# A two-layer diffusion backbone: token-mix steps in another order, the backward scan on GpSimd, the last norm cut up

**Profiler page.** One profiled execution on the slowest core, in us unless ns is written; L12 is line 12 of the kernel. 1 busy time (PEld: TensorE's weight loads), 2 busy tenths in 40 slices (PEclk: granted clock), 3 DMA queues, 4 the chain that ended last, 5 costly groups with the idle time before them and its releaser, 6 DMA issues.

```text
span 2431.8 us, 41057 instructions; the slowest of 8 cores (2420.0 to 2431.8 us)
## 1 busy us (share of the span) xinstructions
PE 2026.5 (83%) x14778; PEld 1003.3 (41%) x14778; DVE 1213.2 (50%) x2096; ACT 1110.8 (46%) x1370; POOL 160.7 (7%) x179
## 2 busy tenths in 40 slices
PE   0677777999986799998996877679999779999996
PEld 0233333555543355544552432235555334444443
DVE  1454556222234666664665664551223346566667
ACT  2433344889985311111225433459999741111114
POOL 1010122000000000000000011220000000000000
PEclk9888888999998899998998988889999989999998
DMA  9512203240042244444100032030000503222004
GB/s 180 144 33 59 35 18 63 37 61 12 1 71 35 42 70 70 70 63 77 18 10 0 27 74 35 18 64 2 2 1 2 87 1 51 37 35 38 16 1 139
DMA packets 85952, 109.41 MB, mean 45 GB/s; under 512 B 8128, under 2 KB 62912, under 8 KB 85504
## 3 DMA queue, kind: packets, MB, share of 16 engines
q0 software_dynamic: 67968, 71.05, 19.9%
q1 hardware_dynamic: 17792, 35.75, 4.6%
HBM read 169.18 MB, written 8.39 MB: 73 GB/s over the span
## 4 chain that ended last, share of the span: by engine, by line
PE 67%; ACT 11%; DVE 8%; issue 7%; DMA 6%; SPq 1%; POOL 0%; DVEq 0%; ACTq 0%; POOLq 0%
PE psS L515 49%; PE psO L515 7%; PE psT L515 6%; ACT PT L866 6%; PE psO L795 3%; DMA Wvu<-w_in_ext 2%; DVE X L473 2%; ACT sqn L866 2%; DMA rope<-ropeR 1%; DVE tmp L1100 1%; DVE t L1071 1%; ACT eg L866 1%; DVE tmpn L1100 1%; DMA wadaB<-w_ada 1%; SPq L1522 1%
## 5 line engine op out<-in xcount | busy, mean ns | idle before, releaser
L866 ACT ACTIVATE PT<-psS 128x1536 bf16<-128x1536 f32 (+1 forms) x392 | 532.6, 1484 | 49.8 <-PE psS L515 46.8
L515 PE MATMUL psS<-H,W 128*128 128x512 bf16 (+1 forms) x1968 | 424.2, 372 | 14.2 <-ACT H L866 13.0
L515 PE MATMUL psS<-h,W 128*128 128x512 bf16 (+1 forms) x1972 | 428.7, 369 | 2.6 <-ACT rl L866 1.3
L473 DVE SCALAR_TENSOR_TENSOR X<-psS,modT,X 128x512 f32<-128x512 f32 (+1 forms) x578 | 403.3, 718 | 50.3 <-PE psS L515 25.3
L866 ACT ACTIVATE rl<-psS 128x512 f32<-128x512 f32 (+1 forms) x246 | 140.6, 572 | 589.3 <-PE psS L515 584.7
L1071 DVE TENSOR_TENSOR h<-rl 128x512 bf16<-128x512 f32 (+1 forms) x288 | 190.5, 663 | 370.4 <-ACT rl L866 370.4
L515 PE MATMUL psS<-qTh,kTm 128*128 128x512 bf16 (+1 forms) x1168 | 314.9, 378 | 29.3 <-ACT PT L866 22.7
L515 PEld LDWEIGHTS psS<-H,W 128*128 128x128 bf16 x1968 | 194.1, 99 | 230.2 <-issue 27.8
L515 PEld LDWEIGHTS psS<-h,W 128*128 128x128 bf16 x1972 | 193.0, 98 | 213.1 <-issue 5.4
L795 PEld LDWEIGHTS psO<-vaug,PT 128*128 128x128 bf16 x4640 | 188.9, 98 | 116.6 <-issue 46.1
L795 PE MATMUL psO<-vaug,PT 128*128 128x65 bf16 x4640 | 205.2, 194 | 18.4 <-DVE otok L1071 13.1
(11 more groups left out here) (277 smaller groups left out, 1932.2 us busy)
## 6 DMA issues: line engine op xcount, KB each, us to landing
W<-w_ff POOLq DMA_DIRECT2D x32, 1024.0 KB, 10.1
wadaB<-w_ada POOLq DMA_DIRECT2D x12, 1024.0 KB, 15.3
X<-xT SPq DMA_DIRECT2D x4, 2048.0 KB, 26.5
rope<-ropeR SPq DMA_DIRECT2D x16, 512.0 KB, 3.3
outT<-ost SPq DMA_DIRECT2D x32, 256.0 KB, 2.5
wadaC<-w_ada POOLq DMA_DIRECT2D x6, 1024.0 KB, 9.9
wadaA<-w_ada POOLq DMA_DIRECT2D x4, 1024.0 KB, 26.4
rope<-ropeP SPq DMA_DIRECT2D x8, 512.0 KB, 3.3
```

Of the source, the lines that this page charges most:

```text
L473: return e.scalar_tensor_tensor(out=X[:, oc, t0:t0 + n], in0=src, scalar=mod(l, gvi, oc, 1 if bi == 0 else 0), in1=X[:, oc, t0:t0 + n], op ...
L515: return e.matmul(out, lhsT, rhs, start=start, stop=stop)
L866: return e.activation(out=out, in_=in_, func=func, **kw)
```

**Starting point.**

- median of 3 runs: 2433.84 us (2432.71 to 2508.13)
- profiled execution: 2433.4 us, span 2431.8 us on its slowest core (5)
- spans of the cores: 2420.0 to 2431.8 us, granted clock 0.932 to 0.937
- busy, share of the span: TensorE 83%, VectorE 50%, ScalarE 46%, GpSimd 7%
- layer 0: start and mix: 0 to 415.5 us
- last chunk state in layer 0 and 1: 190.3 and 1418.4 us
- pooling outputs and query latents: 215 to 278 and 1443 to 1502 us
- retention outputs: 278 to 415.5 and 1502 to 1628 us
- ScalarE's squares of block 2 of layer 0 end: 78.7 us
- moved by DMA, 43 to 63 and 63 to 84 us: 263 and 222 GB/s

**Task.**

```
hx = modulate(rmsnorm(x, norm_mix), sh1, sc1)
rq, rk, rv, rg, cq, ckv, kpe, u = split(hx @ w_in)      # 4x256, 256, 128, 32, 256
ret  = silu(rg) * head_norm(retention_bidir(rope(rq), rope(rk)/8, rv))   # 4 heads of 64, chunks of 128, two directions
mla  = softmax attention of rmsnorm(cq) @ w_uq on rmsnorm(ckv) @ w_ukv and rope(kpe)   # 8 heads
pool = (windowed mean of u - u) @ w_pool * pool_scale   # windows 2, 4, 8, 16
x = x + g1 * (concat(ret, mla, pool) @ w_out)
x = x + g2 * relu(modulate(rmsnorm(x), sh2, sc2) @ w_ff1)**2 @ w_ff2
out = rmsnorm(x, norm_final)                            # after both layers, latent tokens only
```

**Patch.** The same arithmetic, in another order:

- Start: SyncE loads X blocks 3 and 4 only after the first rope table of layer 0; modulation pieces 4 and 5 are loaded when X blocks 2 and 3 have landed (before: both at block 1) and stand one block later in the list.
- Rotation: the cosine product is made at the step `k` or `q`; the sine product is written back into its PSUM bank, and the sum goes with it.
- The scan is one step, all on GpSimd, sixteen times a product and a sum of 128 columns, ahead of the shared latents; the folded weights and the first windowed means are woven into these.
- Pooling outputs and query latents are woven into each other. `Wqg` becomes two tiles, `Wq` loaded early and `Wg` behind the last latent.
- Retention outputs in a new order: the gate (`og`) of a block in its own block, `var` in banks 0 and 1 with its products as a step `mr` of their own, the next block's queries in the middle, its gate matmuls after `mr`.
- End: the last MLP job's outputs are woven with the final norm, the last block's squares follow their updates by pairs of channels, and its sums are a step `e` of two matmuls each, in bank 7. `on_pool` would let GpSimd make some of the final products; it returns False for all, so all `F` stay on VectorE with the same four buffers.

```diff
@@ mix_plan
-        if l == 0 and b < 2:
-            out.append(("A", 4 + b))
+        if l == 0 and b in (1, 2):
+            out.append(("A", 3 + b))
...
-    out += merge(shared(2) + shared(3) + shared(4) + shared(5) + folded, [("scan", i) for i in range(1, NT - 1)])
...
-    out += pool(qblocks[0]) + means(0)
-    for i in range(len(qblocks) + 1):
-        if i < len(qblocks):
-            out += [("c", qblocks[i], 0), ("c", qblocks[i], 1)]
-        if i:
-            out.append(("cs", qblocks[i - 1], "q"))
-    out.append(("L", "qg"))
-    for i in range(1, len(qblocks)):
-        out += means(i)
+    out.append(("scan",))
+    out += merge(shared(2) + shared(3) + shared(4) + shared(5), folded + pool(qblocks[0]))
+    out.append(("L", "q"))
+    means, latents = [], []
+    for i, b in enumerate(qblocks):
+        px = [("px", b, oc) for oc in range(8)]
+        means += px[0:4] + (pool(qblocks[i + 1]) if i + 1 < nq else []) + px[4:8]
+        latents += [("c", b, 0), ("c", b, 1), ("cs", b, "q")]
+    latents.append(("L", "g"))
+    out += means[0:8] + merge(latents, means[8:-8]) + means[-8:]
...
-        S = [("S", b, cp, par) for cp in range(len(tiles_of(b)) // 2) for par in range(2)]
-        Q = queries(nxt) if nxt else []
-        if nxt:
-            out += S[0:2] + [Q[0]] + S[2:3] + [Q[2]] + S[3:4] + [Q[1]] + prev[0:2] + [Q[3]] + prev[2:5]
-        else:
-            out += S + prev[0:5]
-        out += [("o", b, 0), ("o", b, 1)] + prev[5:8]
-        if nxt:
-            out += gate(nxt)
-        else:
-            out += [("L", "uq")] + [("Vt", kt) for kt in range(8)]
-        out += [("var", b, 0), ("var", b, 1)]
-        out += [("K", b, h) for h in range(3)]
-        if nxt:
-            out += [("og", nxt, 0), ("og", nxt, 1)]
-        out += [("K", b, h) for h in range(3, 8)]
-    out += ends(qblocks[-1]) + [("L", "outm")] + [("Vt", kt) for kt in range(8, NT)]
+        w = [("w", qblocks[i - 1], oc) for oc in range(8)] if i else []
+        out += [("S", b, cp, par) for cp in range(len(tiles_of(b)) // 2) for par in range(2)] + keys(b, 0, 1) + w[0:2]
+        out += [("og", b, 0), ("og", b, 1), ("o", b, 0), ("o", b, 1)] + w[2:4]
         if nxt:
+            out += [("q", nxt, 0)] + w[4:5] + [("var", b, 0), ("var", b, 1)] + w[5:6] + [("q", nxt, 1)] + w[6:8]
+            out += [("qs", nxt, 0), ("qs", nxt, 1), ("mr", b, 0), ("mr", b, 1), ("g", nxt, 0)] + keys(b, 2, 3) + [("g", nxt, 1)] + keys(b, 4, 5, 6, 7)
         else:
+            V = [("Vt", kt) for kt in range(NT)]
+            out += [("L", "uq"), ("L", "outm")] + V[0:2] + [("var", b, 0), ("var", b, 1)] + w[4:8] + V[2:6]
+            out += [("mr", b, 0), ("mr", b, 1)] + keys(b, 2, 3, 4) + V[6:8] + keys(b, 5, 6, 7)
+            out += [("w", b, oc) for oc in range(8)] + V[8:]
@@ mlp_plan
     if final:
-        steps += [("F", blocks[-2], c) for c in range(8)] + norm_sums(blocks[-1], "fin") + [("F", blocks[-1], c) for c in range(8)]
+        b, f2 = blocks[-2], [("f2", len(jobs) - 1, oc) for oc in range(8)]
+        steps += merge(f2[0:3], [("G", b, i, "fin") for i in range(4)], [("F", blocks[-3], c) for c in range(8)]) + [("E", b, "fin")]
+        for i in range(4):
+            steps += (f2[3:4] if i == 0 else f2[2 * i + 2:2 * i + 4]) + [("G", last, i, "fin"), ("e", last, i)]
+        steps += [("F", b, c) for c in range(8)] + [("E", last, "fin")] + [("F", last, c) for c in range(8)]
@@ dve_program
+        def cosines(t, src, r0, n, key):
             e.wait_ge(*s.own("dve"))
-            tt(out, t1[r0:128, 0:n], t2[r0:128, 0:n], ALU.add).then_inc(*s.up("dve", (key[0] + "T",) + key[1]))
+            tt(t[r0:128, 0:n], src, rope[r0:128, 0, 0:n], ALU.mult).then_inc(*s.up("dve", (key[0] + "1",) + key[1]))
+
+        def sines(t, sw, r0, n, out, key):
+
+            tt(sw, sw, rope[r0:128, 1, 0:n], ALU.mult).then_inc(*s.up("dve", (key[0] + "2",) + key[1]))
+            e.wait_ge(*s.own("dve"))
+            tt(out, sw, t[r0:128, 0:n], ALU.add).then_inc(*s.up("dve", (key[0] + "T",) + key[1]))
@@ pool_program
+                elif op == "scan":
+                    e.wait_ge(*s.at("dve", ("S", l, NT - 1)))
+                    for i in range(1, NT - 1):
+                        e.wait_ge(*s.own("pool"))
+                        e.tensor_tensor(out=Ug[:, :, :], in0=Ub[:, i - 1, :].rearrange("p (a i) -> p a i", a=2), in1=bc(Gp[:, 1, :], 2, [128, 2, 64]),
+                                        op=ALU.mult).then_inc(*s.up("pool"))
+                        e.wait_ge(*s.own("pool"))
+                        e.tensor_tensor(out=Ub[:, i, :], in0=Ub[:, i, :], in1=Ug[:, :, :].rearrange("p a i -> p (a i)"), op=ALU.add).then_inc(
+                            *s.up("pool", ("scan", l, i)))
@@ sp_program
-        for bi in range(2, 5):
-            load_x(bi)
+        load_x(2)
...
+                    if l == 0 and q == "k" and bi == 1:
+                        load_x(3)
+                        load_x(4)
```

More of the change, by code:

```diff
@@ L145, in queries, with keys @@
         return [("q", b, 0), ("q", b, 1)] + ([("qs", b, 0), ("qs", b, 1)] if b else [])
[L147 to L154, removed]
+    def keys(b, *hs):
+        return [("K", b, h) for h in hs]
+    out += keys(0, *range(8)) if l == 1 else []
+    out += queries(qblocks[0]) + [("g", qblocks[0], 0), ("g", qblocks[0], 1)]
@@ L244, in mlp_plan @@
     ada = [] if final else [("A", j) for j in range(12)]
-    for it in range(len(jobs) + 1):
+    for it in range(len(jobs) + (0 if final else 1)):
         main = []
@@ L460, in build_nc @@
     ost = [alloc("ost%d" % i, [128, 512], F32) for i in range(4)]
+    ost += [at(87424 + 2048 * i, "ost%d" % (4 + i), [128, 512], F32) for i in range(4)]
     assert base[0] <= late
@@ L479, in build_nc, with on_pool @@
     MPLAN = [mlp_plan(QB[l], l == 1) for l in range(2)]
+    def on_pool(bi, c):
+        return False
+    place_of, tile_in, made = {}, {}, [0, 0]
+    for bi_ in QB[1]:
+        for c_ in range(8):
+            p_ = on_pool(bi_, c_)
+            k_ = 4 * p_ + made[p_] % 4
+            place_of[bi_, c_] = (k_, tile_in.get(k_))
+            tile_in[k_] = (bi_, c_)
+            made[p_] += 1
     def bank16(b, c0, c1):
@@ L817, in mlp @@
                     projection(l, st[1], st[2], st[3])
-                elif st[0] == "E":
+                elif st[0] == "E" and not (st[2] == "fin" and st[1] == QB[l][-1]):
                     sums((st[2], l + 1 if st[2] == "mix" else l), st[1], st[3])
+                elif st[0] == "e":
+                    _, bi, i, b = st
+                    n = BLK[bi][1]
+                    e.wait_ge(*s.at("act", ("sq", ("fin", l), bi, i)))
+                    if i == 0:
+                        free(b)
+                    for c in (2 * i, 2 * i + 1):
+                        o = mm(bank(b, 0, 128, 0, n), ones[:, :], sqn[:, c, 0:n], c == 0, c == 7)
+                    o.then_inc(*s.up("pe", ("norm", ("fin", l), bi) if i == 3 else None))
                 elif st[0] == "A":
@@ L872, in squares @@
             kind, l = nm
-            if i == 0:
+            if kind == "fin" and bi == QB[l][-1]:
+                e.wait_ge(*s.at("dve", ("fx", l, 8 * len(QB[l]) - 1, 2 * i + 1)))
+                if i == 0:
+                    e.wait_ge(*s.at("pe", last["sq"]))
+            elif i == 0:
                 if kind == "mlp":
@@ L1187, in mix @@
                 t0, n = BLK[blk_of(bi) if op == "Vt" else bi if op != "wc" else 0]
[L1188 removed]
+                if op in ("k", "q"):
+                    p = st[2]
+                    if bi:
+                        if p == 0:
+                            e.wait_ge(*s.at("rope", (l, op, bi)))
+                        e.wait_ge(*s.at("act", ("raw" + op, l, bi, p)))
+                        cosines((t1, t2)[p], bank(b, 0, 128, 0, n), 0, n, (op, (l, bi, p)))
+                elif op in ("ks", "qs"):
                     p, q = st[2], op[0]
[L1190 to L1193 removed]
                     out = kT[:, p, t0:t0 + n] if q == "k" else qT[bi % 2][:, p, 0:n]
[L1195 removed]
+                    e.wait_ge(*s.at("pe", (op, l, bi, p)))
+                    sines((t1, t2)[p], bank(b, 0, 128, 0, n), 0, n, out, (q, (l, bi, p)))
                 elif op == "kt":
@@ L1514, in pool_program @@
                 first_weights(1)
+        for bi, c in place_of:
+            if on_pool(bi, c):
+                t0, n = BLK[bi]
+                k, earlier = place_of[bi, c]
+                e.wait_ge(*s.at("act", ("rs", ("fin", 1), bi)))
+                if earlier:
+                    e.wait_ge(*s.at("out%d" % k, earlier))
+                e.tensor_tensor(out=ost[k][:, 0:n], in0=X[:, c, t0:t0 + n], in1=rsn[bi % 2][:, 0:n], op=ALU.mult).then_inc(*s.up("pool"))
+                if c == 7:
+                    s.up("pool", ("tf", ("fin", 1), bi, 7), 0)
+                e.wait_ge(*s.own("pool"))
+                e.tensor_tensor(out=ost[k][:, 0:n], in0=ost[k][:, 0:n], in1=bc(AFin[:, c], 1, [128, n]), op=ALU.mult).then_inc(*s.up("pool", ("ost", bi, c)))
```

128 lines of the change are left out of this document (55 added, 73 removed).

**Outcome.** The kernel now needs 2.2% less time.

The changed kernel takes 2378.8 us (median of 4 runs) against 2433.3 us for the kernel before on the same chip: ratio 0.978, 95% interval 0.976 to 0.980. The forecast was 2352 us; the gain is 54.5 us instead of 81. The chip of the experiments disturbed some cores at times, so for the first four experiments the ratio's interval is wide, and the lengths of stages say more.

The account below looks back on a forecast made before the run. The token-mix stages were taken as bound by waits between in-order queues. Terms summed to 88.5 us; less 7 for small waits, 81.5, giving 2352 us from 2433.4. Own range 2328 to 2374, wider range 2322 to 2390.

Parts of the forecast that it names:

- rival (a): VectorE is the one queue for both woven strands: latents save 12 us per layer instead of 23; 2384 us; chance 0.20.
- three signs: Woven part's granted clock falls, TensorE waits there for VectorE's updates at each step, or the gate's idle exceeds 5 us.
- Start: Layer 0's start: earlier rope table removes VectorE's 7.33 us wait, modulation piece 4 comes earlier; gain 8.5 us.
- Cosines before sines: Rotations: first bank freed earlier, swapped bank one instruction later; gain zero, bounds -6 and +4 us over 24 rotations.
- Shared latents and scan: Scan on GpSimd takes 18.3 us plus 2.0 of cast, hidden with 8 us to spare; gain 0 and +1 us.
- Rival (b): GpSimd's scan becomes the bound at twice its price, some 5 us late per layer; 2362 us; chance 0.06.
- Pooling and latents: Pooling outputs and query latents woven: gain 21 us in layer 0, 25 in layer 1; together bounds 24 and 50.
- VectorE is the longer: Woven pooling and latents, layer 0: VectorE needs 40 us, TensorE 36.7, so VectorE sets the length.
- Retention: Retention outputs: block period 24.4 us for 30.3; gain 17.6 us in layer 0, 13.9 in layer 1; bounds 10 and 50.
- late next: Retention block: gate matmuls wait for the variance's banks, TensorE idle from 12.9 to 17.65 us, then at half clock.
- Tail: End of layer 1: squares and sums follow updates, last update stays near its place; gain 1.5 us, bounds -1 and +4.
- Rival (c): Woven stages and retention blocks slower if the granted clock stays at 1.2 GHz; 2455 us; chance 0.04.

Follow-up runs that it names:

- the first four experiments: Changed kernel with one part undone each: weave of pooling and latents, ratio 0.991; retention order, 0.984; end, 0.979; scan on GpSimd, 0.978.
- experiment 9: Changed kernel with its start as before (X blocks 3 and 4, modulation pieces 4 and 5 in old places): 2392.8 us, ratio 0.981.
- experiment 4: Changed kernel with the backward scan on VectorE again, woven into the shared latents, cast on GpSimd behind it: 2382.8 us, ratio 0.978.
- experiment 7: Changed kernel with all pooling outputs and means woven evenly into the query latents: 2373.2 us, ratio 0.976.
- experiment 5: Changed kernel with the variance's products (step mr) moved ahead of the sine products in each retention block: 2354.0 us, ratio 0.968.
- Experiment 8: Changed kernel with variance products first, pooling evenly woven, and the end's block 3 sums behind five output groups instead of three: 2346.4 us, ratio 0.966.
- experiment 6: Changed kernel with four attention-key matmuls of each retention block moved ahead of the gate matmuls: 2366.1 us, ratio 0.973.

**Why the prediction was right, and where it missed.**

The direction and the range (2322 to 2390) held; the size did not. 27 us of 81 are missing, and the result lies next to rival (a), 2384, not to the forecast. The terms that were mis-sized are the retention and the weave. Part of that is the base: "one core can stand for all" was not true of single stages, as core 5's layer 1 shows above. None of the three signs that I named for being wrong came: the clock of the woven part rose, TensorE doesn't wait there for VectorE's updates at each step, and the gate's idle stayed under 5 us. They didn't catch a shortfall of this kind. The gains below are of core 5, with the medians of the eight cores where they differ.

- **Start, 8.5 us.** 8.0 on the profiled core, 6.1 by the medians. The late table was named rightly. What I missed is that the two edits belong together: alone, the new rotation makes the same wait 9 us longer (experiment 9).
- **Cosines before sines, 0 (-6 to +4).** Measured alone, 4.3 us less time: 11 less in the retention, 6 more in the start with the table late, 3 more in the shared latents. Zero was near only as a net, which is luck. With the start mended, the rotation is the larger part of the 18 us won in the retention; the order adds 7 to 8. I saw it as a matter of one bank, and it is one of what stands behind the product on VectorE.
- **Shared latents and scan, 0 and +1.** -1.9 and +2.1, by the medians 0.2 and 2.3. The scan's price (32 x 0.57, cast 2.0) was met to the hundredth, and it had cover. What I didn't weigh are the tables of the shared keys: VectorE waits 3.41 us for the last one in layer 0 and twice over 2 us in layer 1, and pooling stands behind it. Rival (b) is out. On GpSimd a step takes 1.14 us, on VectorE two instructions of 0.28, so twice as long. The Trainium skill (GPSIMD Engine Reference, Engine selection) puts such two-input work on GpSimd at about 2 times VectorE's. This case agrees for a step of the scan, and the slower engine costs nothing here: putting the scan back on VectorE gained nothing (experiment 4).
- **Pooling and latents, 21 and 25.** 17.6 and 18.2, by the medians 18.9 and 13.5. The step that failed is "VectorE is the longer". I took the larger of two sums over the whole stage. TensorE is full in the woven part, VectorE sets the pace in the eight outputs ahead and the eight behind, and the parts add: to the first query or key matmul 44.5 us for my 40 in layer 0, 39.9 for 33.8 in layer 1. Weaving these too wins 5.6 us in all (experiment 7).
- **Retention, 17.6 and 13.9.** 8.5 and 5.3, by the medians 9.4 and 8.7. The wait named as late next was there, at its place and size (4.54 us, 4.75 forecast), and removing it wins 25 us (experiment 5). The period failed. By block in layer 0 the gains were 0, 0.1, 4.1, 3.5 and 0.75 us, where I forecast 0.5, 3.8, 4.9, 5.9 and 2.5. In layer 1 they were -2.9, 4.0, 3.3 and 0.9 for 2, 4.5, 4.9 and 2.5. On core 5 the outputs fell to half clock in three of the six blocks that have such a period, where the walk ran them at full clock. But the third big block of layer 0 takes 25.2 to 26.1 us for 24.4 also on the five cores whose outputs are at full clock, where the gate starts 18.1 us into the block, 0.45 later than forecast, and the rest is lost behind it. The 7 us that I took off for hand-overs of 0.2 to 0.4 us were too few. In the first block of each layer the outputs wait 1.63 and 2.99 us for GpSimd's scaled queries: the cover of 8.2 us that I gave them exists only from the second block on. How the shortfall divides between these was not measured.
- **Tail, +1.5.** -3.5, by the medians -1.3. I wrote that the sums of block 3 wait for ScalarE, and then left the last update near where it was. Five groups wait with them: 3.3 us on every core, and 1.7 more on core 5 by the clock. Experiment 8 takes 3.8 back on core 5 and 2.1 elsewhere. I also expected the span to end about 12 us after the last update; it is 16.6.
- **Rival (a), half the weave.** Its numbers fit (a block 27, 2384), its reason doesn't: VectorE is not the bound of a block, since with the same 15.98 us of work in another order it takes 22.2.
- **Rival (c), slower by the clock.** In the weave the granted clock is 0.94 and 0.95 instead of 0.89 and 0.79. The Trainium skill (TensorE: Matmul & The Clock Gate, A second HAM failure mode: psum-queue depth-cycling) tells of throughput lost between bursts that cycle through banks. Here such groups, all woven, held a granted clock of 1.00 on three cores and 0.90 to 0.97 on five (experiment 7), so cycling alone need not cost clock. What takes it on the five cores stays open.

**What to carry to other kernels.**

When a wait is called "late next", price its removal in the same breath: here it was a small reordering on VectorE and worth nearly half as much as the whole change. Where two strands are woven, bound each part of the weave by its own fullest engine and add the parts; the larger of two totals is only a lower bound. An edit that moves an instruction earlier in an in-order queue moves its waits earlier too, so look at what stood behind it and ran in that time. And read a stage on all cores before you price it: here one core's stage was 4 us and more off the median of the eight.

**What the runs showed of the hardware.**

- VectorE's product written back in place into PSUM takes 0.69 us for 128x512 f32, the same as into SBUF.
- GpSimd's dependent tensor_tensor of 128 columns in float32 takes 0.40 (with the factor broadcast) and 0.45 us, 0.57 from start to start; my estimate from 512 and 256 columns of bfloat16 was 0.43.
- TensorE at half clock can cost more than the idle that leads to it: in a retention block 2.3 us of slower matmuls and 1.5 us of idle went together.
- The idle just before a group doesn't tell the clock it gets. Behind 3.8 to 4.5 us the gate's eight matmuls took 3.2 to 3.57 us on all cores. Behind 3.15 us the end's eight sums took 3.57 on one core and 1.89 on seven, and in experiment 5, behind the same 3.15 us, 3.2 to 3.57 on seven and 1.89 on one. Behind 0.42 us the gate took 1.89 or, on six cores in one block, 2.95 to 3.5; in experiment 6 it took 3.34 with keys in the idle and waits of 1.03 and 0.42 us among them. What decides between them stays open.
- A rope table of 512 KB and one of half that both landed 3.4 to 3.6 us after their issue (medians of 64 loads each, single loads 3.1 to 8.4).
